# Query products ordered by input tile instead of by head pair at the start of a hybrid attention, pooling and MLP block

## The chip, the cores and the metric

The kernel runs on all 8 cores of one Trainium2 chip. Each core computes its own 256 of the 2048 frames (two sets of 128) and everything of the earlier frames that they need; the cores don't exchange data. The metric is the device time in microseconds of the slowest core.

## What is computed

One layer of a streaming encoder, in float32, over 16 meta tokens and 2048 frames of width 1024:

```
z = rmsnorm(h, norm1_g) @ w_in
q, k, v = z[..., :512], z[..., 512:1024], z[..., 1024:1536]     # 8 heads of 64
f_logit = z[..., 1536:1544] + b_f
u = z[..., 1544:]                                               # 512 pooled channels
a = forgetting_attention(q, k, v, f_logit)
p = multiscale_pool(u, w_pool, pool_scale)                      # trailing windows of 2, 4, 8, 16
h = h + concatenate([a, p]) @ w_out
up = causal_dwconv(rmsnorm(h, norm2_g) @ w_up, conv_w, conv_b)
h = h + (silu(gate) * val) @ w_down
y = rmsnorm(h, normf_g)
```

The part that matters here is the first one: the products of the core's own frames with the query and the pooling columns of w_in, and then the value products of all frames.

## The kernel before

**Split products.** TensorE multiplies pairs of rounded numbers: every operand is split into a high part, a rounded copy that ScalarE writes, and a low part, the difference, that VectorE writes. Each product is made of three matmuls (high by high, high by low, low by high). So a 128x128 tile of weights by a tile of the input costs three matmuls, and nothing of it can start before a transfer has landed, ScalarE has copied it, and VectorE has taken the difference.

**The first stage.** The core's own 292 columns (two sets of 128 with 2 frames of halo for the convolution and 16 for the pooling windows) stand in `xo_raw` as 8 input tiles of 128 channels. Query weights come as 4 slabs of 128x1024, one for each head pair m, with all 8 input tiles in it. `project` (L1448) does one slab after the other: 8 input tiles by three matmuls of 260 columns into one PSUM bank. Then come 4 slabs of pooling weights (u, 292 columns). The first two query slabs are loaded and split in halves (HALVED), the own columns in halves of 4 tiles. Ahead of all this TensorE runs 19 matmuls on a tile of ones, whose result nobody reads (WARM, L1652).

**Norm factors.** RMS norm is applied after the products, to the result. ScalarE squares the raw columns (`squares`), VectorE adds the squares of the tiles (`add_squares`), TensorE sums over the partitions with a tile of ones (`stats`, L1475), VectorE takes the mean (first half of `factors`, L1034), ScalarE the root (`roots`), VectorE the reciprocal (L1036). Part 0 is the core's own columns, part 1 the first block of 272 columns of all frames, parts 2 to 8 the next blocks of 256.

**Value products.** `values(b)` (L1478) makes units of 24 matmuls of 260 columns, each for one tile of 128 frames and one half of the value columns. Block 0 has six units: three tiles with the first half, then three with the second. Unit 0 waits for the low parts of value slabs 0 and 1, unit 3 for those of slabs 2 and 3 (`WV_lo`). Units from 4 on reuse a PSUM bank and wait until ScalarE has copied out the unit four before it (`values_out`, L742 and L744), which in turn waits for the factors of part 1 laid out by token (`token_factors`, L1047 and L1051).

**Queues.** Every engine runs its instructions in the order in which the program writes them; there is no scheduler. All loads go through one queue, that of SyncE, in the order of the text (L516 to L535). A load into a reused buffer waits there for the low part that was read from it, and holds up the loads behind it. VectorE's order around the value slabs 2 and 3 is: low parts of slabs 0 and 1, a copy-out of u, mean and reciprocal of part 1, `minus_ident`, the token factors, the next copy-out of u, and only then the low parts of slabs 2 and 3.

Of the kernel before, what the change touches and what calls it, by code (L numbers as in the profile page):

```python
# [18 lines left out]
ALU = mybir.AluOpType  # L19
# [6 lines left out]
P = 128  # L26
# [164 lines left out]
EARLY_ITEMS = 5  # L191
HALVED = 2
WARM = 19

# [34 lines left out]
def encoder_block(nc, i_, out):  # L229
    with ExitStack() as ctx:  # L230
# [3 lines left out]
        def sem(name):  # L234
            return ctx.enter_context(nc.semaphore(name))
# [100 lines left out]
        first_landed = [sem(f"first_landed{x}") for x in range(2 * HALVED)]  # L336
        first_hi, first_lo = sem("first_hi"), sem("first_lo")
        xo_landed, x_landed = ([sem(f"{n}{half}") for half in range(2)] for n in ("xo_landed", "x_landed"))
        xk_landed = [sem(f"xk_landed{s}") for s in range(KEY_RAW)]
# [90 lines left out]
        def used(i):  # L430

            kind, n = STREAM[i]
            return {"q": (proj_done, Q_UNIT + n + 1), "u": (proj_done, U_UNIT + n + 1), "pool": (map_done, GROUPS),
                    "out": (out_done, n + 1), "gate": (up_done, 2 * n + 1), "value": (up_done, 2 * n + 2),
                    "down": (dn_done, n + 1)}[kind]
# [27 lines left out]
        def _(sp):  # L463
# [14 lines left out]

            def load_own(half):
                k0, k1 = HALVES[half]  # L480
                sp.dma_start(xo_raw[:, k0:k1, :], i_["xq"][:, k0:k1, :]).then_inc(xo_landed[half], 16)

# [35 lines left out]
            load_first(0, 0)  # L518
            load_own(1)
            load_first(0, 1)  # L520
            for half in range(2):
                load_first(1, half)
            sp.dma_start(small[:, gains.stop:], i_["small"][:, gains.stop:]).then_inc(small_landed, 16)
            for i in range(HALVED, AT["u", 2]):
                load_weights(i)
            load_x(0, 0)
            load_x(0, 1)
            for i in range(AT["u", 2], AT["k", 0]):
                load_weights(i)
# [137 lines left out]
        def _(act):  # L667
# [24 lines left out]
            def landed(part, half):  # L692
                act.wait_ge(xo_landed[half] if part == 0 else x_landed[half], 16 * max(1, part))

# [108 lines left out]
            act.wait_ge(gains_landed, 16)  # L803
            x_hi(0, 0)
            first_split_hi(0, 0)
            x_hi(0, 1)
            first_split_hi(0, 1)
            for half in range(2):
                first_split_hi(1, half)
            act.wait_ge(small_landed, 16)  # L810
            split_hi(AT["q", 2])
            squares(0, 0)
            squares(0, 1)
            split_hi(AT["q", 3])
            split_hi(AT["u", 0])
            split_hi(AT["u", 1])
            roots(0)
            x_hi(1, 0)
            x_hi(1, 1)
            split_hi(AT["u", 2])  # L820
            squares(1, 0)
            squares(1, 1)
            split_hi(AT["u", 3])
            split_hi(AT["v", 0])
            split_hi(AT["v", 1])
            roots(1)
# [168 lines left out]
        def _(dve):  # L995
# [16 lines left out]
            def key_x_lo(x):  # L1012
# [4 lines left out]
                                               ALU.mult, ALU.subtract).then_inc(xklo_done, 1)  # L1017

            def add_squares(part):
                _, _, xq, cols, _ = normed(part)  # L1020
                n = cols.stop - cols.start
                dve.wait_ge(sq_done, 2 * (part + 1))
                for step, half in enumerate((4, 2, 1)[0:adds(part)]):
                    if step:
                        dve.wait_ge(add_done, adds_through(part - 1) + step)
                    nc.vector.tensor_tensor(xq[:, 0:half, 0:n], xq[:, 0:half, 0:n], xq[:, half:2 * half, 0:n],
                                            ALU.add).then_inc(add_done, 1)

            def factors(part):

                factor = normed(part)[4]
                n = normed(part)[3].stop - normed(part)[3].start
                dve.wait_ge(stats_done, part + 1)
                nc.vector.tensor_scalar(factor, stat_ps[:, 0:n], 1.0 / D, EPS, ALU.mult, ALU.add).then_inc(mean_done, 1)  # L1034
                dve.wait_ge(root_done, part + 1)
                nc.vector.reciprocal(factor, factor).then_inc(rstd_done, 1)  # L1036
# [107 lines left out]
            dve.wait_ge(gains_landed, 16)  # L1144
            x_lo(0, 0)
            first_split_lo(0, 0)
            x_lo(0, 1)
            first_split_lo(0, 1)
            for half in range(2):
                first_split_lo(1, half)  # L1150
            dve.wait_ge(small_landed, 16)
            split_lo(AT["q", 2])
            add_squares(0)
            split_lo(AT["q", 3])
            split_lo(AT["u", 0])
            split_lo(AT["u", 1])
            factors(0)
            queries_out(0)
            x_lo(1, 0)
            queries_out(1)  # L1160
            x_lo(1, 1)
            queries_out(2)
            split_lo(AT["u", 2])
            queries_out(3)
            split_lo(AT["u", 3])
            add_squares(1)
            pools_out(0)
            split_lo(AT["v", 0])
            split_lo(AT["v", 1])
            pools_out(1)  # L1170
            factors(1)
            dve.wait_ge(consts, 6)
# [6 lines left out]
            for b in range(BLOCKS):  # L1179
                if b:  # L1180
                    factors(b + 1)
                    token_factors(b)
                if b + 1 < BLOCKS:
                    x_lo(b + 2, 0)
                    x_lo(b + 2, 1)
                    add_squares(b + 2)
                    if 2 <= b < 6:
                        split_lo(AT["k", b - 2])
# [249 lines left out]
        def _(pe):  # L1438
            def split_products(dst, w, w0, moving, ks, first=True, last=True):
# [6 lines left out]
                return mm  # L1446

            def project(u, i, c0):  # L1448

                w, w0 = weights(i)  # L1450
                if i >= HALVED:
                    pe.wait_ge(*lo_sem(i))
                if u >= 6:

                    pe.wait_ge(proj_out, u - 5)
                for k in range(KT):
                    if u < HALVED and k in (HALVES[0][0], HALVES[1][0]):
                        pe.wait_ge(first_lo, 2 * u + 1 + k // HALVES[1][0])
                    if u == 0:
                        pe.wait_ge(xlo_done, k + 1)  # L1460
                    mm = split_products(sets(own_ps[u % 6][:, 0:SETS * (SU - c0)]), w, w0,
                                        lambda b, k: sets(xo.part(b)[:, k, :])[:, :, c0:SU], [k], k == 0, k == KT - 1)
                mm.then_inc(proj_done, 1)
# [14 lines left out]
            def values(b):  # L1478
                pe.wait_ge(xlo_done, KT * (b + 2))
                for v in range(units_before(b), units_before(b + 1)):  # L1480
                    t, e = V_UNITS[v]
                    if t == 0:
                        for i in (2 * e, 2 * e + 1):
                            pe.wait_ge(*lo_sem(AT["v", i]))
                    if v >= 4:
                        pe.wait_ge(v_out, v - 3)
                    else:
                        pe.wait_ge(proj_out, v + 3)
                    x, cols = tile_cols(t)
# [159 lines left out]

            pe.wait_ge(ones_set, 1)  # L1650
            for _ in range(WARM):
                nc.tensor.matmul(turn_ps[:, 0:P], ones[:, :], ones[:, :], start=True, stop=True)  # L1652
            pe.wait_ge(consts, 6)
            pe.wait_ge(ones_set, 8)
            for m in range(PAIRS):
                project(Q_UNIT + m, AT["q", m], REACH)
                if m == 2:
                    stats(0)
            for g in range(GROUPS):
                project(U_UNIT + g, AT["u", g], 0)  # L1660
            stats(1)
            for b in range(BLOCKS):
# [101 lines left out]
def host(inputs):  # L1764
# [10 lines left out]
    def channel_tiles(w):  # L1775
# [6 lines left out]
    shared = {  # L1782
        "w_k": channel_tiles(w_in[:, AW:2 * AW]), "w_q": channel_tiles(w_in[:, 0:AW]),
        "w_u": channel_tiles(w_in[:, o_p:]),
# [58 lines left out]
```

## Time and profile before

| | |
|---|---|
| runs, us | 563.69 (median), 563.49, 593.14 |
| profiled execution, us | 559.18 |
| its span on the slowest core (core 2), us | 557.5 |
| spans of cores 0 to 7, us | 554.4, 557.1, 557.5, 556.8, 555.8, 555.9, 553.8, 556.5 |
| PE busy | 543.3 us, 97% of the span |
| DVE, ACT, POOL busy | 403.6, 309.5, 80.1 us |
| moved by DMA | 71.66 MB, mean 129 GB/s |

PE is TensorE, DVE VectorE, ACT ScalarE, POOL GpSimd, SPq the queue of SyncE. The span is the time from the first to the last instruction of a core. The profiled execution took 1.7 us more than its span, and the median of the runs is 4.5 us above the profiled execution. All rows below are of this one execution, of core 2 where no other core is named.

### The profile page before, as it was taken

How to read it: one execution, taken by the hardware profiler on the slowest of the kernel's cores; microseconds unless marked ns; L12 is line 12 of the kernel's file. 1: busy time of each engine (PE TensorE's matmuls, PEld its weight loads, DVE VectorE, ACT ScalarE, POOL GpSimd, SP SyncE). 2: the span in 40 equal slices, each digit the busy share in tenths (PEclk: the TensorE clock that was granted, in tenths of full speed). 3: DMA queues.
4: the chain of work that ended last, by engine and by line, in shares of the span. 5: the costliest groups of instructions: out<-in, count | busy, mean ns of one | idle time of the engine just before them, and what ended most of it. 6: DMA issues, size and time to landing. Idle time of an engine off the chain costs nothing.

```text
span 557.5 us, 10269 instructions; the slowest of 8 cores (553.8 to 557.5 us)
## 1 busy us (share of the span) xinstructions
PE 543.3 (97%) x3874; PEld 520.1 (93%) x3874; DVE 403.6 (72%) x752; ACT 309.5 (56%) x608; POOL 80.1 (14%) x62
## 2 busy tenths in 40 slices
PE   6999999999999999999999999999999999999994
PEld 5999999999999999999999989999999999999993
DVE  3788577886376545466667765979899988898862
ACT  5656567773765231077878766663345434434434
POOL 1000000001794001054555320000000000000000
PEclk9899999999999999999999999999999999999998
DMA  8962245452353430311322174737577765655402
GB/s 227 322 196 58 81 127 108 121 138 48 75 139 94 122 73 9 87 40 40 83 71 43 36 189 127 216 119 216 170 213 194 208 184 180 185 188 186 155 1 75
DMA packets 28528, 71.66 MB, mean 129 GB/s; under 512 B 2752, under 2 KB 15168, under 8 KB 27840
## 3 DMA queue, kind: packets, MB, share of 16 engines
q1 hardware_dynamic: 28480, 71.01, 45.5%
q8 instruction: 31, 0.51, 0.4%
q14 instruction: 17, 0.14, 0.1%
HBM read 65.72 MB, written 1.05 MB: 120 GB/s over the span
## 4 chain that ended last, share of the span: by engine, by line
PE 95%; DMA 2%; DVE 1%; ACT 1%; SPq 0%; issue 0%; DVEq 0%; ACTq 0%
PE bank L1443 47%; PE bank L1493 18%; PE bank L1734 10%; PE bank L1616 8%; PE bank L1607 3%; PE bank L1560 3%; PE bank L1606 3%; DMA xo_raw<-in_xq 2%; PE bank L1577 1%; PE bank L1475 1%; PE bank L1544 1%; PE bank L1746 1%; PE bank L1570 1%; PE bank L1590 0%; DVE xo_lo L1008 0%; ACT h L971 0%
## 5 line engine op out<-in xcount | busy, mean ns | idle before, releaser
L1493 PE MATMUL bank<-WV_hi,xT_hi 128*128 128x260 f32 x272 | 78.4, 288 | 0.0
L1493 PE MATMUL bank<-WV_hi,xT_lo 128*128 128x260 f32 x272 | 76.9, 283 | 0.0
L1493 PE MATMUL bank<-WV_lo,xT_hi 128*128 128x260 f32 x272 | 76.7, 282 | 0.0
L772 ACT ACTIVATE prob<-bank,gate 128x260 f32<-128x260 f32 (+3 forms) x136 | 55.2, 423 | 37.3 <-PE bank L1607 16.3
L1616 PE MATMUL bank<-prob,V 128*65 128x260 f32 (+3 forms) x272 | 68.0, 333 | 0.0
L1443 PE MATMUL bank<-xk_hi,WK_hi 128*128 128x416 f32 (+1 forms) x160 | 56.6, 354 | 0.0
L1443 PE MATMUL bank<-xk_lo,WK_hi 128*128 128x416 f32 (+1 forms) x160 | 55.6, 347 | 0.0
L1443 PE MATMUL bank<-xk_hi,WK_lo 128*128 128x416 f32 (+1 forms) x160 | 55.5, 347 | 0.0
L1493 PEld LDWEIGHTS bank<-WV_hi,xT_hi 128*128 128x128 f32 x272 | 51.2, 188 | 0.2
L1493 PEld LDWEIGHTS bank<-WV_lo,xT_hi 128*128 128x128 f32 x272 | 51.1, 188 | 0.2
L1493 PEld LDWEIGHTS bank<-WV_hi,xT_lo 128*128 128x128 f32 x272 | 51.2, 188 | 0.0
L1606 PE MATMUL bank<-Q,K 128*128 128x260 f32 (+3 forms) x136 | 46.4, 342 | 0.0
L1560 PE MATMUL bank<-Q,K 128*128 128x260 f32 (+3 forms) x136 | 44.9, 335 | 0.0
L727 ACT ACTIVATE xk_hi<-raw,small 128x416 fp32r<-128x416 f32 (+1 forms) x40 | 24.9, 639 | 34.4 <-PE bank L1443 21.4
L1343 DVE SCALAR_TENSOR_TENSOR cv<-up,small,cv 128x256 f32<-128x256 f32 x84 | 40.6, 485 | 2.9
L1016 DVE SCALAR_TENSOR_TENSOR xk_lo<-raw,small,xk_hi 128x416 fp32r<-128x416 f32 (+1 forms) x40 | 27.5, 714 | 19.5 <-ACT xk_hi L727 19.4
L1443 PE MATMUL bank<-xg_hi,slot_a_hi 128*128 128x260 f32 x136 | 38.8, 285 | 0.0
L1443 PE MATMUL bank<-xg_lo,slot_a_hi 128*128 128x260 f32 x136 | 38.5, 283 | 0.0
L1443 PE MATMUL bank<-xg_hi,slot_a_lo 128*128 128x260 f32 x136 | 38.3, 281 | 0.0
L1607 PE MATMUL bank<-Q,K 128*128 128x260 f32 (+3 forms) x136 | 37.9, 279 | 0.0
L960 ACT ACTIVATE hid_hi<-cv 128x256 fp32r<-128x256 f32 x21 | 8.8, 418 | 50.7 <-DVE cv L1354 50.7
L604 POOL TENSOR_TENSOR K<-K 64x2064 fp32r<-64x2064 f32 x7 | 32.3, 4617 | 31.0 <-ACT K L763 30.9
(248 smaller groups left out, 1627.4 us busy)
## 6 DMA issues: line engine op xcount, KB each, us to landing
raw_late<-in_w_gate SPq DMA_DIRECT2D x21, 512.0 KB, 4.6
raw_late<-in_w_value SPq DMA_DIRECT2D x21, 512.0 KB, 4.7
raw_late<-in_w_down SPq DMA_DIRECT2D x21, 512.0 KB, 4.5
x_raw<-in_xb SPq DMA_DIRECT2D x14, 512.0 KB, 5.4
raw<-in_xk SPq DMA_DIRECT2D x32, 208.0 KB, 3.4
K<-K SPq DMA_DIRECT2D x8, 516.0 KB, 4.2
raw_late<-in_w_out SPq DMA_DIRECT2D x5, 512.0 KB, 5.9
raw_first<-in_w_u SPq DMA_DIRECT2D x4, 512.0 KB, 13.8
```

The lines of the kernel that those rows point to most:

```text
L604: nc.gpsimd.tensor_tensor(K1[h % 2][rows, :], K32[rows, h // 2, :], K2[h % 2][rows, :].bitcast(F32), ALU.subtract).then_inc(klo_done, 1)
L727: nc.scalar.activation(to.hi[:, 0:n], key_raw(x), ACT.Copy, scale=const("g1", k)).then_inc(xkhi_done, 1)
L772: nc.scalar.activation(prob[s % PROBS][:, c0:QN], score_ps[s % 3][:, c0:QN], ACT.Exp, scale=SCALE, bias=gate[:, n, h:h + 1]).then_inc(exp_ ...
L1016: nc.vector.scalar_tensor_tensor(to.lo[:, 0:n], key_raw(x), const("g1", k), to.hi[:, 0:n].bitcast(F32), ALU.mult, ALU.subtract).then_inc(x ...
L1343: nc.vector.scalar_tensor_tensor(sets(to[:, :]), sets(up[w][:, :])[:, :, tap:SET + tap], t[tap], sets(to[:, :]), ALU.mult, ALU.add).then_i ...
L1443: mm = nc.tensor.matmul(dst, w.part(a)[:, w0 + k * P:w0 + (k + 1) * P], moving(b, k), start=first and x == 0 and y == 0, stop=last and x = ...
L1493: mm = nc.tensor.matmul(v_ps[v % 4][:, 0:VH], x.part(a)[:, k, cols], WV.part(c)[:, w0:w0 + VH], start=k == 0 and y == 0, stop=k == KT - 1 ...
L1560: mm = nc.tensor.matmul(ps[:, c0:QN], K2[h % 2][:, k0:k0 + P], Q2[:, h, c0:QN], start=True, stop=True)
L1606: nc.tensor.matmul(ps[:, c0:QN], K2[h % 2][:, k0:k0 + P], Q2[:, h, c0:QN], start=True, stop=False)
L1607: mm = nc.tensor.matmul(ps[:, c0:QN], K1[h % 2][:, k0:k0 + P], Q1[:, h, c0:QN], start=False, stop=True)
L1616: nc.tensor.matmul(o_ps[h % 2][0:VD, c0:QN], V32[:, n, h, :], prob[s % PROBS][:, c0:QN], start=n == 0, stop=True, skip_group_check=True).t ...
L1734: mm = nc.tensor.matmul(y_ps[n][:, :], hid[j % 2].part(a)[:, t * SET:(t + 1) * SET], w.part(b)[:, c * HALF:(c + 1) * HALF], start=False, s ...
```

## The change

It does six things.

1. Query weights are laid out anew on the host: a slab holds two input tiles and all 512 query columns. `queries()` takes the place of four calls of `project`: for each of the 8 input tiles k it does the 4 head pairs by three matmuls, into four PSUM banks at once. It waits for the own tile k and for slab k//2.
2. The own columns are loaded in four quarters of two tiles (`load_own`), each ahead of the slab with the same tiles, and ScalarE and VectorE split them in that order (`own_hi`, `own_lo`). Only the first query slab is loaded and split in halves.
3. All four pooling slabs and the second piece of `small` are loaded ahead of the first block of all frames (`load_x(0, ...)`), and split ahead of it.
4. The 19 matmuls on ones are gone.
5. `factors` is divided in `means` and `factors`, and the adding of the squares of part 1 stands behind the low parts of value slabs 0 and 1.
6. `stats(1)` stands inside `values(0)`, after its first two units, instead of ahead of it; the squares of part 0 are taken in two steps between the splits, and `stats(0)` comes after all queries instead of after three of four.

The numbers of matmuls of each kind, of bytes loaded and of splits stay what they were, but for the 19. The core of the diff:

```diff
-HALVED = 2
-WARM = 19
+HALVED = 1
...
             load_own(0)
             load_first(0, 0)
-            load_own(1)
             load_first(0, 1)
-            for half in range(2):
-                load_first(1, half)
+            for g in range(1, KT // 2):
+                load_own(g)
+                load_weights(AT["q", g])
+            for i in range(AT["u", 0], AT["v", 0]):
+                load_weights(i)
             sp.dma_start(small[:, gains.stop:], i_["small"][:, gains.stop:]).then_inc(small_landed, 16)
-            for i in range(HALVED, AT["u", 2]):
-                load_weights(i)
             load_x(0, 0)
             load_x(0, 1)
-            for i in range(AT["u", 2], AT["k", 0]):
+            for i in range(AT["v", 0], AT["k", 0]):
                 load_weights(i)
...
+            def own_hi(g):
+                act.wait_ge(xo_landed[g], 16)
+                for k in (2 * g, 2 * g + 1):
+                    nc.scalar.activation(xo.hi[:, k, :], xo_raw[:, k, :], ACT.Copy, scale=const("g1", k)) \
+                        .then_inc(xhi_done, 1)
...
             pools_out(0)
             split_lo(AT["v", 0])
             split_lo(AT["v", 1])
+            add_squares(1)
             pools_out(1)
+            means(1)
             factors(1)
...
+            def queries():
+
+                for k in range(KT):
+                    i = AT["q", k // 2]
+                    w, _ = weights(i)
+                    if i < HALVED:
+                        pe.wait_ge(first_lo, k + 1)
+                    else:
+                        pe.wait_ge(*lo_sem(i))
+                    pe.wait_ge(xlo_done, k + 1)
+                    for m in range(PAIRS):
+                        w0 = k % 2 * AW + m * P
+                        for y, (a, b) in enumerate(PASSES):
+                            mm = nc.tensor.matmul(sets(own_ps[Q_UNIT + m][:, 0:QN]), w.part(a)[:, w0:w0 + P],
+                                                  sets(xo.part(b)[:, k, :])[:, :, REACH:SU], start=k == 0 and y == 0,
+                                                  stop=k == KT - 1 and y == 2)
...
                 for v in range(units_before(b), units_before(b + 1)):
+                    if v == 2:
+                        stats(1)
...
-            pe.wait_ge(ones_set, 1)
-            for _ in range(WARM):
-                nc.tensor.matmul(turn_ps[:, 0:P], ones[:, :], ones[:, :], start=True, stop=True)
             pe.wait_ge(consts, 6)
             pe.wait_ge(ones_set, 8)
-            for m in range(PAIRS):
-                project(Q_UNIT + m, AT["q", m], REACH)
-                if m == 2:
-                    stats(0)
+            queries()
+            stats(0)
             for g in range(GROUPS):
                 project(U_UNIT + g, AT["u", g], 0)
-            stats(1)
```

The queue of SyncE at its start, before (`in_xq` are the own columns, `in_x` the first block of all frames, `raw` and `raw_first` the eight buffers of raw weights; the size is that of one load):

```order
L516 DMA small<-in_small 128x8
L481 DMA xo_raw<-in_xq 128x1168
L512 DMA raw<-in_w_q 128x512
L481 DMA xo_raw<-in_xq 128x1168
L512 DMA raw<-in_w_q 128x512 x3
L523 DMA small<-in_small 128x230
L477 DMA raw_first<-in_w_q 128x1024 x2
L477 DMA raw_first<-in_w_u 128x1024 x2
L491 DMA x_raw<-in_x 128x1088 x2
L477 DMA raw_first<-in_w_u 128x1024 x2
```

and now:

```order
L515 DMA small<-in_small 128x8
L480 DMA xo_raw<-in_xq 128x584
L511 DMA raw<-in_w_q 128x512 x2
L480 DMA xo_raw<-in_xq 128x584
L477 DMA raw<-in_w_q 128x1024
L480 DMA xo_raw<-in_xq 128x584
L477 DMA raw_first<-in_w_q 128x1024
L480 DMA xo_raw<-in_xq 128x584
L477 DMA raw_first<-in_w_q 128x1024
L477 DMA raw_first<-in_w_u 128x1024 x4
L524 DMA small<-in_small 128x230
L490 DMA x_raw<-in_x 128x1088 x2
```

Own columns and query slabs now alternate, and the first block of all frames moved behind two more pooling slabs.

ScalarE from its first cast to the pooling slabs, before:

```order
L714 ACTIVATE xo_hi<-xo_raw,small 128x292 x4
L801 ACTIVATE first_hi<-raw 128x512
L714 ACTIVATE xo_hi<-xo_raw,small 128x292 x4
L801 ACTIVATE first_hi<-raw 128x512 x3
L689 ACTIVATE first_hi<-raw_first 128x1024
L703 ACTIVATE xo_sq<-xo_raw 128x1168 x2
L689 ACTIVATE first_hi<-raw_first 128x1024 x3
```

and now:

```order
L701 ACTIVATE xo_hi<-xo_raw,small 128x292 x2
L810 ACTIVATE first_hi<-raw 128x512 x2
L701 ACTIVATE xo_hi<-xo_raw,small 128x292 x2
L688 ACTIVATE first_hi<-raw 128x1024
L701 ACTIVATE xo_hi<-xo_raw,small 128x292 x2
L688 ACTIVATE first_hi<-raw_first 128x1024
L712 ACTIVATE xo_sq<-xo_raw 128x1168
L701 ACTIVATE xo_hi<-xo_raw,small 128x292 x2
L688 ACTIVATE first_hi<-raw_first 128x1024
L712 ACTIVATE xo_sq<-xo_raw 128x1168
L688 ACTIVATE first_hi<-raw_first 128x1024 x3
```

The two squares moved: the first stands between the third and the fourth quarter, the second behind the last query slab.

TensorE where the values begin (`x_sq` by `ones` is `stats(1)`), before:

```order
L1443 MATMUL bank<-xo_lo,first_hi 128x292
L1443 MATMUL bank<-xo_hi,first_lo 128x292
L1475 MATMUL bank<-x_sq,ones 128x272 x2
L1493 MATMUL bank<-WV_hi,xT_hi 128x260
L1493 MATMUL bank<-WV_lo,xT_hi 128x260
```

and now:

```order
L1536 MATMUL bank<-WV_lo,xT_hi 128x260
L1536 MATMUL bank<-WV_hi,xT_lo 128x260
L1516 MATMUL bank<-x_sq,ones 128x272 x2
L1536 MATMUL bank<-WV_hi,xT_hi 128x260
L1536 MATMUL bank<-WV_lo,xT_hi 128x260
```

The sum over the partitions now has 48 value matmuls ahead of it, and 24 instead of 72 between it and unit 3. The order of VectorE between the mean of part 1 and the low parts of value slabs 2 and 3 is the same before and now.

## Rows read from the trace of the kernel before

**Rows 1.** Page, part 4: share of the chain that ended last, by engine
```profile
PE 95%; DMA 2%; DVE 1%; ACT 1%; SPq 0%; issue 0%; DVEq 0%; ACTq 0%
```

**Rows 2.** Waits of PE, whole span: us in total, times, longest
```profile
PE bank L1443 <- DVE first_lo L1141: 5.2, 2, 3.4
```

**Rows 3.** Chain that ended last, 0 to 60 us: start, length, what
```profile
2.18 9.46 DMA xo_raw<-in_xq
...
14.79 9.31 PE bank L1443 x60
24.09 0.98 PE bank L1475 x4
25.07 15.83 PE bank L1443 x120
40.90 0.92 PE bank L1475 x4
41.82 17.32 PE bank L1493 x144
```

**Rows 4.** Timeline of SPq: start and length of issue of single loads
```profile
4.33 1.54 SPq L512 DMA_DIRECT2D raw<-in_w_q  x1
6.69 0.71 SPq L477 DMA_DIRECT2D raw_first<-in_w_q  x1
7.45 0.75 SPq L477 DMA_DIRECT2D raw_first<-in_w_q  x1
```

**Rows 5.** DMA view of the same three loads: KB, us from issue to landing
```profile
raw<-in_w_q SPq DMA_DIRECT2D x1, 256.0 KB, 9.3
raw_first<-in_w_q SPq DMA_DIRECT2D x1, 512.0 KB, 8.5
raw_first<-in_w_q SPq DMA_DIRECT2D x1, 512.0 KB, 9.8
```

**Rows 6.** Timeline of ACT and DVE, 11 to 21 us: start, length, what, idle before
```profile
11.66 1.82 ACT L714 ACTIVATE xo_hi<-xo_raw,small 128x292 fp32r<-128x292 f32 x4 [1.80 <-DMA xo_raw<-in_xq]
16.23 2.23 ACT L703 ACTIVATE xo_sq<-xo_raw 128x1168 f32<-128x1168 f32 x2
18.37 1.99 ACT L689 ACTIVATE first_hi<-raw_first 128x1024 fp32r<-128x1024 f32 x2
18.49 2.17 DVE L1026 TENSOR_TENSOR xo_sq<-xo_sq 128x1168 f32<-128x1168 f32 x2 [0.83 <-ACT xo_sq L703]
```

**Rows 7.** Timeline of DVE, 35 to 50 us
```profile
35.02 2.04 DVE L1026 TENSOR_TENSOR x_sq<-x_sq 128x1088 f32<-128x1088 f32 x2
37.35 2.38 DVE L1000 TENSOR_TENSOR WV_lo<-raw,WV_hi 128x1040 fp32r<-128x1040 f32 x2
41.86 0.44 DVE L1034 TENSOR_SCALAR rstd<-bank 128x272 f32<-128x272 f32 x1 [1.75 <-PE bank L1475]
42.80 1.85 DVE L1036 RECIPROCAL rstd<-rstd 128x272 f32<-128x272 f32 x1 [0.50 <-ACT rstd L732]
46.50 2.38 DVE L1000 TENSOR_TENSOR WV_lo<-raw_first,WV_hi 128x1040 fp32r<-128x1040 f32 x2
```

**Rows 8.** Timeline of ACT: end of the first unit's copy-out
```profile
50.05 0.25 ACT L744 ACTIVATE fz<-bank,rstd_tok 128x4 f32<-128x4 f32 x1
```

**Rows 9.** Windows of PE: length, busy (matmuls), granted clock, DMA share, GB/s
```profile
2.00:5.00 3.00, 3.00 (x16) 1.00 0.91 188
5.00:7.00 2.00, 2.00 (x20) 1.00 0.91 202
12.00:18.00 6.00, 4.21 (x20) 0.50 1.01 336
```

**Rows 10.** The same window on core 0
```profile
12.00:18.00 6.00, 4.12 (x34) 1.00 0.98 336
```

**Rows 11.** Chain of core 0, the same 60 matmuls
```profile
13.92 7.59 PE bank L1443 x60
```

**Rows 12.** Timeline of PE: the first query matmul, with the idle time before it
```profile
10.86 0.36 PE L1443 MATMUL bank<-xo_hi,first_hi 128*128 128x260 f32 x1 [3.37 <-DVE first_lo L1141]
```

**Rows 13.** Chain of core 3: landing of its third query slab
```profile
6.35 10.06 DMA raw_first<-in_w_q
```

More of the change, by code:

```diff
@@ L336, in encoder_block @@
         first_landed = [sem(f"first_landed{x}") for x in range(2 * HALVED)]
-        first_hi, first_lo = sem("first_hi"), sem("first_lo")
-        xo_landed, x_landed = ([sem(f"{n}{half}") for half in range(2)] for n in ("xo_landed", "x_landed"))
+        first_hi, first_lo, q_used = sem("first_hi"), sem("first_lo"), sem("q_used")
+        xo_landed, x_landed = ([sem(f"{n}{part}") for part in range(parts)]
+                               for n, parts in (("xo_landed", KT // 2), ("x_landed", 2)))
         xk_landed = [sem(f"xk_landed{s}") for s in range(KEY_RAW)]
@@ L432, in used @@
             kind, n = STREAM[i]
-            return {"q": (proj_done, Q_UNIT + n + 1), "u": (proj_done, U_UNIT + n + 1), "pool": (map_done, GROUPS),
+            return {"q": (q_used, n + 1) if n < KT // 2 - 1 else (proj_done, Q_UNIT + PAIRS), "u": (proj_done, U_UNIT + n + 1), "pool": (map_done, GROUPS),
                     "out": (out_done, n + 1), "gate": (up_done, 2 * n + 1), "value": (up_done, 2 * n + 2),
@@ L477, in load_weights, with load_own @@
                 sp.dma_start(raw[s][:, 0:width(i)], i_["w_" + kind][n]).then_inc(raw_landed[s], 16)
-            def load_own(half):
-                k0, k1 = HALVES[half]
-                sp.dma_start(xo_raw[:, k0:k1, :], i_["xq"][:, k0:k1, :]).then_inc(xo_landed[half], 16)
+            def load_own(g):
+                sp.dma_start(xo_raw[:, 2 * g:2 * g + 2, :], i_["xq"][:, 2 * g:2 * g + 2, :]).then_inc(xo_landed[g], 16)
             def load_x(b, half):
@@ L692, in landed @@
             def landed(part, half):
-                act.wait_ge(xo_landed[half] if part == 0 else x_landed[half], 16 * max(1, part))
+                if part:
+                    act.wait_ge(x_landed[half], 16 * part)
+                else:
+                    for g in (2 * half, 2 * half + 1):
+                        act.wait_ge(xo_landed[g], 16)
+            def own_hi(g):
+                act.wait_ge(xo_landed[g], 16)
+                for k in (2 * g, 2 * g + 1):
+                    nc.scalar.activation(xo.hi[:, k, :], xo_raw[:, k, :], ACT.Copy, scale=const("g1", k)) \
+                        .then_inc(xhi_done, 1)
             def squares(part, half):
@@ L803, in _ @@
             act.wait_ge(gains_landed, 16)
-            x_hi(0, 0)
+            own_hi(0)
             first_split_hi(0, 0)
-            x_hi(0, 1)
             first_split_hi(0, 1)
-            for half in range(2):
-                first_split_hi(1, half)
-            act.wait_ge(small_landed, 16)
+            own_hi(1)
+            split_hi(AT["q", 1])
+            own_hi(2)
             split_hi(AT["q", 2])
             squares(0, 0)
+            own_hi(3)
+            split_hi(AT["q", 3])
             squares(0, 1)
-            split_hi(AT["q", 3])
             split_hi(AT["u", 0])
             split_hi(AT["u", 1])
+            split_hi(AT["u", 2])
             roots(0)
+            split_hi(AT["u", 3])
+            act.wait_ge(small_landed, 16)
             x_hi(1, 0)
             x_hi(1, 1)
-            split_hi(AT["u", 2])
+            split_hi(AT["v", 0])
+            split_hi(AT["v", 1])
             squares(1, 0)
             squares(1, 1)
-            split_hi(AT["u", 3])
-            split_hi(AT["v", 0])
-            split_hi(AT["v", 1])
             roots(1)
@@ L1017, in key_x_lo, with own_lo @@
                                                ALU.mult, ALU.subtract).then_inc(xklo_done, 1)
+            def own_lo(g):
+                for k in (2 * g, 2 * g + 1):
+                    dve.wait_ge(xhi_done, k + 1)
+                    nc.vector.scalar_tensor_tensor(xo.lo[:, k, :], xo_raw[:, k, :], const("g1", k),
+                                                   xo.hi[:, k, :].bitcast(F32), ALU.mult, ALU.subtract) \
+                        .then_inc(xlo_done, 1)
             def add_squares(part):
@@ L1027, in add_squares, with means @@
                                             ALU.add).then_inc(add_done, 1)
-            def factors(part):
+            def means(part):
                 factor = normed(part)[4]
@@ L1034, in factors @@
                 nc.vector.tensor_scalar(factor, stat_ps[:, 0:n], 1.0 / D, EPS, ALU.mult, ALU.add).then_inc(mean_done, 1)
+            def factors(part):
+                factor = normed(part)[4]
                 dve.wait_ge(root_done, part + 1)
@@ L1144, in _ @@
             dve.wait_ge(gains_landed, 16)
-            x_lo(0, 0)
+            own_lo(0)
             first_split_lo(0, 0)
-            x_lo(0, 1)
             first_split_lo(0, 1)
-            for half in range(2):
-                first_split_lo(1, half)
-            dve.wait_ge(small_landed, 16)
+            own_lo(1)
+            split_lo(AT["q", 1])
+            own_lo(2)
             split_lo(AT["q", 2])
-            add_squares(0)
+            own_lo(3)
             split_lo(AT["q", 3])
             split_lo(AT["u", 0])
+            add_squares(0)
             split_lo(AT["u", 1])
+            means(0)
+            split_lo(AT["u", 2])
             factors(0)
             queries_out(0)
-            x_lo(1, 0)
             queries_out(1)
-            x_lo(1, 1)
             queries_out(2)
-            split_lo(AT["u", 2])
             queries_out(3)
             split_lo(AT["u", 3])
-            add_squares(1)
+            dve.wait_ge(small_landed, 16)
+            x_lo(1, 0)
+            x_lo(1, 1)
             pools_out(0)
@@ L1180, in _ @@
                 if b:
+                    means(b + 1)
                     factors(b + 1)
@@ L1446, in split_products @@
                 return mm
+            def queries():
[4 more added lines that the diff above has]
+                        pe.wait_ge(first_lo, k + 1)
+                    else:
+                        pe.wait_ge(*lo_sem(i))
[6 more added lines that the diff above has]
+                                                  stop=k == KT - 1 and y == 2)
+                        if k == KT - 1:
+                            mm.then_inc(proj_done, 1)
+                    if k % 2 and k < KT - 1:
+                        mm.then_inc(q_used, 1)
             def project(u, i, c0):
                 w, w0 = weights(i)
-                if i >= HALVED:
-                    pe.wait_ge(*lo_sem(i))
+                pe.wait_ge(*lo_sem(i))
                 if u >= 6:
@@ L1456, in project @@
                 for k in range(KT):
[L1457 to L1460, printed above, removed]
                     mm = split_products(sets(own_ps[u % 6][:, 0:SETS * (SU - c0)]), w, w0,
@@ L1782, in host @@
     shared = {
-        "w_k": channel_tiles(w_in[:, AW:2 * AW]), "w_q": channel_tiles(w_in[:, 0:AW]),
+        "w_k": channel_tiles(w_in[:, AW:2 * AW]),
+        "w_q": w_in[:, 0:AW].reshape(KT // 2, 2, P, AW).transpose(0, 2, 1, 3).reshape(KT // 2, P, 2 * AW),
         "w_u": channel_tiles(w_in[:, o_p:]),
```

## The prediction

> **What bounds the kernel now.** I read the page's chain first: 95% of what ended last is PE [rows 1]. Then the waits of PE over the whole span: but for the start-up it waited for one thing only, 5.2 us in two pieces for the low part of the first query slab [rows 2]. From 14.79 us on PE never waits. So the change can act in one way alone: by the moment at which PE gets through the stage that it touches, and by any new wait. The chain of the first 60 us gives the marks [rows 3]: the second half of the own columns lands at 2.18 + 9.46 = 11.64; PE runs without a break from 14.79; sum of squares at 24.09 (0.98); pooling products end at 40.90; `stats(1)` 0.92; values from 41.82. Value matmuls come every 17.32/144 = 0.1203 us, so unit 3 (72 matmuls on) starts at 41.82 + 8.66 = 50.5. Query matmuls of 260 columns take the same, so the 96 pooling ones in the 15.83 us take (15.83 - 24 x 0.1203)/96 = 0.1348. What follows unit 3 is PE work that doesn't change (507.0 us to the end), so I forecast the start of unit 3.
>
> **Loads.** All go through one queue and land in order, so a load's landing is set by the KiB up to its end. Before, 1428 KiB are in at 11.64 (second half of the own columns), 2196 at 4.33 + 9.3 = 13.6 (fourth half slab), 2823 at 6.69 + 8.5 = 15.2 (third slab), 3335 at 7.45 + 9.8 = 17.25 (fourth) [rows 3 to 5]. In the new order slab 1 is complete at 1612 KiB, slab 2 at 2416, the last quarter at 2708, slab 3 at 3220. Read off between those marks: 12.1, 14.2, 14.9 and 16.8 us. The total up to the value slabs is the same, so those land as before.
>
> **Queries, PE's side.** PE can take tiles 2 and 3 once slab 1 is split: 12.1, plus a 1024 cast of 1.99/2 = 1.0 [rows 6] and its low part, 2.38/2 = 1.2 [rows 7]: 14.4. The 24 matmuls of tiles 0 and 1 need about 5.2 us at half rate and fit before that if they start by 9.2; before, the first began at 10.86 behind four casts [rows 12], now two casts and smaller loads precede it, so I take 9. From 14.4, 72 matmuls take 8.7 at full rate (23.1), and some 2 us more if the clock stays low till 18.7.
>
> **Queries, ScalarE's and VectorE's side.** This ends later. From slab 2's landing, 14.2, ScalarE does: cast 1.0, first square 2.23/2 = 1.1, two tiles of the last quarter 1.82/2 = 0.9, slab 3 1.0, second square 1.1, first pooling slab 1.0 [rows 6]: 20.3. VectorE then takes that slab's low part (1.2) ahead of the adding of squares (2.17) [rows 6, 7]: 23.7. `stats(0)` waits for it: 23.7 + 0.98 = 24.7, pooling products 96 x 0.1348 = 12.9: they end at 37.6, where before they ended at 40.90 [rows 3]. That is the gain, 3.3 us, and 0.9 more since `stats(1)` is not ahead of the values.
>
> **Is unit 0 ready at 37.6?** Before, from the end of `stats(0)` at 25.07 to the low part of value slab 1 at 37.35 + 2.38 = 39.73, VectorE needed 14.7 us, with 2.04 for squares that now come later [rows 3, 7]: 12.6 for the same instructions, so 24.7 + 12.6 = 37.3. Ready, with 0.3 to spare; the cover is thin, and each us that it slips counts in full.
>
> **The new wait.** `stats(1)` now ends after units 0 and 1: 37.6 + 48 x 0.1203 + 0.92 = 44.3. Unit 2 takes 2.9, and unit 3 is due at 47.2. But unit 3 needs value slabs 2 and 3, whose low parts stand on VectorE behind the mean of part 1, the root, the reciprocal (1.85), the token factors and a copy-out. Before, from that mean at 41.86 to the end of `WV_lo` at 46.50 + 2.38 = 48.88 passed 7.0 us [rows 7], hidden behind 8.7 us of units 0 to 2 (1.6 spare). Now one unit of 2.9 covers it: 44.3 + 7.0 = 51.3, so PE idles 4.1 us. Queued behind is all of PE. Unit 4 waits for ScalarE's first copy-out, which ended at 50.30, 8.4 after the mean [rows 8]: 52.7, before unit 4 is due at 54.2; nothing is lost there. Later blocks hang on the same chain and had the time of 72 matmuls more.
>
> So unit 3 starts at 51.3 against 50.5: core 2 loses 0.8 us. Gain 4.2, given back 5.0 (4.1 and the moved 0.92). Other cores differ: core 3's third slab lands at 6.35 + 10.06 = 16.4, 1.2 later than core 2's [rows 13], so its chain gives 1.2 more, from a span 0.7 shorter. I add 0.7 for the slowest of eight.
>
 After the 19 it sat idle 3.37 us [rows 12], and from 12 to 18 us the granted clock was 0.50: 20 matmuls [rows 9]. Core 0 kept 1.00 and did 34 [rows 10]. The spell cost core 2 9.31 against 7.59 us for the same 60 matmuls, 1.7 us [rows 3, 11]. The 19 warm-up matmuls were thus wasted on the very core that decides, and their removal costs nothing there. But a wait of 4.1 us between values is longer than the idle that did this, and I expect one such spell behind it: 1.7 us; from below nothing (the level holds, as on core 0), from above two spells' worth, 3.4.
> The Trainium skill ("TensorE: Matmul & The Clock Gate", Part 1) says that the throttled state is the default and that activity lifts it. By that rule dropping the 19 speaks against the change, since the queries now begin at 1.2 GHz. This trace agrees in the slow start of the 19; as far as it goes the lost time lies in front of slab 1's landing. The rival with the slow clock prices the rest.
>
> **Sum:** 0.8 + 0.7 + 1.7 = 3.2 us on the slowest core. Span 557.5 becomes 560.7, the profiled 559.18 becomes 562.4, and the median of the runs shown, 563.69 (4.5 above the profiled execution), becomes 566.9.
>
> **Rivals.**
> *Faster.* Quarters land sooner. Between 2 and 7 us the transfers made 188 to 202 GB/s, later 336 [rows 9]. If the new order ran nearer the later rate, slab 2 could land 2 us earlier; the whole chain up to the 51.3 moves with it, and if the clock holds too, unit 3 starts at 49.3: -1.2, and with 0.3 for the other cores -0.9: 562.8. It decides from slab 2 landing before 13.4. Against it: the rate rose with time, not with the size of a load, and the clock fell on core 2 after a shorter idle. Chance 0.08.
> *Stall without the slow spell.* 0.8 + 0.7 = 1.5: 565.2. For it speaks core 0, which sat through waits too. Chance 0.15.
> *No effect.* The stall eats exactly the gain, other cores have room: 564. Chance 0.05.
> *Slow clock.* Without the 19 and with gaps at each slab the clock stays low through the queries; till 18.7, 19 of the 72 matmuls are done, the other 53 end at 25.1 in place of the 23.7 that the squares allow: +1.4; with two spells' worth behind the stall (3.4), 0.8 + 0.7 + 1.4 + 3.4 = 6.3: 570.0. Chance 0.17.
> *Forecast,* 565.8 to 568.3: chance 0.55.
>
> **Numbers.** The likeliest is 566.9. The range, 564.3 to 570.1, leaves out the faster case, no effect and the tail of the slow clock. Within 2% is 11 us each way, about what a measurement of this kernel can tell from no change; the whole touched stage is 41 us and PE is busy for most of it, so a gain over 11 is out of reach, and a loss over 11 would need several such stalls: faster 0.01, within 0.97, slower 0.02.
>
> **What would show it.** No ones-matmuls; PE starting near 9 us, waiting for slab 1 until about 14.4; `stats(0)` near 23.7, released by the adding of squares; pooling products ending near 37.6; a wait of PE on `WV_lo` of about 4 us in block 0, at about 47 to 51; granted clock 0.50 in the us behind it; no other wait. It is wrong if that wait is under 2 us, if unit 0 waits for `WV_lo`, or if slab 2 lands outside 13.4 to 15.5.

## The result, and the profile after

The changed kernel takes 567.0 us (median of 20 runs), the kernel before 563.59 on the same occasions: ratio 1.006, 95% interval 1.0048 to 1.0072. It is slower by 0.6%, within 2%. The forecast was 566.9, range 564.3 to 570.1. The profiled execution took 566.52 us, its span 564.7 on core 2, again the slowest; the ratios below leave out executions in which some cores ran at a lowered clock for a long stretch.

Waits of PE over the whole span, changed kernel, core 2 (total us, times, longest), where before had 5.2 us for `first_lo` [rows 2]:

```profile
PE bank L1486 <- DVE first_lo L1162: 9.1, 1, 9.1
PE bank L1536 <- DVE WV_lo L1010: 4.3, 1, 4.3
```

The start-up wait is one piece now: PE has nothing to do until its first query matmul. The only other wait is 0.2 us far behind this stage (L1633). The second line is the new one, and the chain that ended last (start, length, what) shows how it comes about; it answers to [rows 3]:

```profile
9.11 14.07 PE bank L1486 x96
...
23.21 1.49 PE bank L1516 x4
24.70 13.82 PE bank L1468 x96
38.52 5.76 PE bank L1536 x48
44.28 0.93 PE bank L1516 x4
...
45.24 0.45 DVE rstd L1051
...
45.71 0.44 ACT rstd L741
...
49.59 0.37 DVE u L1083
49.95 2.31 DVE WV_lo L1010 x2
...
52.36 11.10 PE bank L1536 x72
```

The pooling products end at 38.52 (before 40.90). After two value units `stats(1)` runs, then the chain leaves PE: mean, root, reciprocal, token factors, a copy-out, the two `WV_lo` splits. That takes 45.21 to 52.27, and PE had one unit of 2.9 us to put under it. Behind the wait 72 matmuls take 11.10 us; before, 144 took 17.32 [rows 3], half of it 8.66.

Windows of PE (length, busy with count, granted clock, DMA share, GB/s):

```profile
20.00:23.00 3.00, 3.00 (x24) 0.81 1.01 331
47.00:50.00 3.00, 1.08 (x9) 1.00 0.01 3
50.00:53.00 3.00, 0.64 (x3) 0.57 0.00 0
53.00:56.00 3.00, 3.00 (x16) 0.50 0.05 9
56.00:59.00 3.00, 3.00 (x22) 0.79 1.02 271
59.00:62.00 3.00, 3.00 (x28) 1.00 0.72 226
...
360.00:372.00 12.00, 12.00 (x93) 0.81 0.61 217
412.00:424.00 12.00, 12.00 (x78) 0.82 0.71 215
```

Two things are to be read here. Between 50 and 59 the granted clock falls to its lower level, 1.2 GHz, as in [rows 9] behind the earlier idle. And it stands at 0.81 in three other places, from some 18.5 to 33.6 us and around 366 and 419, where PE was busy throughout; the kernel before had 1.00 there (101 matmuls instead of 93 in the same 12 us):

```profile
360.00:372.00 12.00, 12.00 (x101) 1.00 0.59 176
```

**Where the 7.2 us between the two spans lie.** Unit 5 ends at 63.46 instead of 41.82 + 17.32 = 59.14: 4.3 us. The remaining 2.9 (564.7 - 63.46 = 501.2 against 557.5 - 59.14 = 498.4) lie behind the touched stage, where the two other stretches at 0.81 are; in the run with the ones below, which has none, that part takes 561.5 - 62.85 = 498.7. Of the 4.3, the first such stretch made the pooling products 13.82 instead of the 12.9 worked out before, and `stats(0)` 1.49 us instead of the 1.25 that it takes below at a clock of 1.00 when it also waits for the squares: 1.2 together. What the change itself did in this execution is 4.3 - 1.2 = 3.1 us.

The timed difference is 3.4. The timed runs of before lie 4.4 above its own profiled execution, and no clock was recorded for them, so the two figures can't be matched more closely.

The 0.81 stretch is not the cause of the loss. The changed kernel was profiled twice more on other chips, and in the second of these executions the clock of cores 2, 3, 6 and 7 was 1.00 in this stage. Core 2 (window, then chain):

```profile
18.00:24.00 6.00, 6.00 (x48) 1.00 1.00 312
```
```profile
24.02 12.88 PE bank L1468 x96
36.89 5.76 PE bank L1536 x48
...
50.73 11.04 PE bank L1536 x72
```

The wait on `WV_lo` is 4.3 us on each of the four. Their pooling products end between 36.9 and 37.95, unit 3 starts between 50.7 and 51.8, and their spans are 559.3 to 561.0, against 557.5 for the slowest core of before.

### The profile page after: what moved, and what is told of

It is laid out like the page before. It is cut to its first block, busy times and chain, and to the rows that moved or that the text cites. A ratio compares the mean times of both kernels' runs of the same rounds, so it can differ in the third digit from the quotient of the medians.

```text
span 564.7 us, 10200 instructions; the slowest of 8 cores (560.7 to 564.7 us)
## 1 busy us (share of the span) xinstructions
PE 543.6 (96%) x3836; PEld 520.5 (92%) x3836; DVE 404.5 (72%) x751; ACT 310.0 (55%) x607; POOL 80.1 (14%) x62
## 4 chain that ended last, share of the span: by engine, by line
PE 95%; DVE 1%; DMA 1%; ACT 1%; issue 1%; SPq 0%; DVEq 0%; ACTq 0%
PE bank L1468 45%; PE bank L1536 17%; PE bank L1771 10%; PE bank L1659 8%; PE bank L1650 3%; PE bank L1603 3%; PE bank L1649 3%; PE bank L1486 2%; DMA raw<-in_w_q 1%; PE bank L1516 1%; PE bank L1620 1%; PE bank L1587 1%; PE bank L1783 1%; PE bank L1613 1%; DVE WV_lo L1010 0%
## 5 line engine op out<-in xcount | busy, mean ns | idle before, releaser
L1536 PE MATMUL bank<-WV_hi,xT_hi 128*128 128x260 f32 x272 | 79.6, 293 | 4.3 <-DVE WV_lo L1010 4.3
L1536 PEld LDWEIGHTS bank<-WV_lo,xT_hi 128*128 128x128 f32 x272 | 52.3, 192 | 0.2
L1468 PE MATMUL bank<-xg_lo,slot_d_hi 128*128 128x260 f32 x128 | 36.4, 285 | 0.0
## 6 DMA issues: line engine op xcount, KB each, us to landing
raw_first<-in_w_u SPq DMA_DIRECT2D x4, 512.0 KB, 12.7
```

The costliest lines, as they stand in the source:

```text
L1468: mm = nc.tensor.matmul(dst, w.part(a)[:, w0 + k * P:w0 + (k + 1) * P], moving(b, k), start=first and x == 0 and y == 0, stop=last and x = ...
```

## The experiments

Each is compared with the kernel before, run beside it on the same chip.

**The moved `stats(1)` alone, in the kernel before.** All of the new loads and the new query order are absent.

```diff
                 for v in range(units_before(b), units_before(b + 1)):
+                    if v == 2:
+                        stats(1)
...
-            stats(1)
```

> The kernel before with one part of the change alone: the sum of squares of part 1 behind the first two value units. My theory: it ends at 40.9 + 5.8 + 0.9 = 47.6 us, the low parts of slabs 2 and 3 7.0 later at 54.6, unit 3 started at 50.5 before: 4.1 us later, plus 1.7 us of slow clock: 569.4 us, ratio 1.010. Rival (VectorE and ScalarE have slack in the old order that takes it up): 564 us, ratio 1.001.

Measured: 565.97 us, ratio 1.0123 (1.0108 to 1.0138), +6.8 us. Waits and windows of its slowest core:

```profile
PE bank L1495 <- DVE WV_lo L1000: 4.3, 1, 4.3
```
```profile
52.00:55.00 3.00, 0.00 (x0) 0.97 0.00 0
55.00:58.00 3.00, 2.39 (x11) 0.50 0.00 0
58.00:61.00 3.00, 3.00 (x16) 0.50 0.79 140
```

The wait and the slow clock appear in the old kernel as soon as this one step is made. It costs 1 us more than expected, as the low level held for up to 6.8 us (on other cores 3.4): the 72 matmuls took up to 11.4 us where 8.66 + 1.7 was expected.

**The changed kernel with `stats(1)` back in its old place.**

```diff
-                    if v == 2:
-                        stats(1)
...
             for g in range(GROUPS):
                 project(U_UNIT + g, AT["u", g], 0)
+            stats(1)
```

> The changed kernel with the sum of squares of part 1 back ahead of value unit 0; all else stays. My theory (the wait of PE before unit 3 and the slow clock behind it eat the gain): the sum ends near 39.8 us, the low parts of value slabs 2 and 3 near 46.9, unit 3 is due at 48.4, so PE doesn't wait there and the clock doesn't fall; 4.0 us of start plus 1.7 us of clock come back: about 561.3 us, ratio to the kernel before 0.996. Rival (the new order of loads and queries itself costs, or the stretch at a clock of 0.81 from 18 to 35 us does): 565 us or more, ratio at or above 1.002.

Measured: 557.65 us, ratio 0.9973 (0.9962 to 0.9984). No wait on `WV_lo`; instead one of 1.2 for the squares of part 1, and then all values without a break (waits, then chain):

```profile
PE bank L1516 <- DVE x_sq L1043: 1.4, 2, 1.2
```
```profile
39.16 1.19 PE bank L1516 x4
40.35 17.31 PE bank L1534 x144
```

The change without the moved `stats(1)` is thus faster by 1.5 us (values from 40.35, before 41.82), and moving `stats(1)` turns that into a loss. The expected 0.996 lies just outside the interval; the wait for the squares, whose adding now stands behind the low parts of value slabs 0 and 1, was not in the expectation.

**The changed kernel with the splits taken out from behind the factors.** `stats(1)` stays where the change put it, but ScalarE and VectorE split value slabs 2 and 3 ahead of root and mean.

```diff
-            roots(1)
...
+            roots(1)
...
+            split_lo(AT["v", 2])
+            split_lo(AT["v", 3])
             pools_out(1)
             means(1)
             factors(1)
...
-            split_lo(AT["v", 2])
-            split_lo(AT["v", 3])
```

> The changed kernel with the splits of value slabs 2 and 3 moved ahead of root and mean of part 1, on ScalarE and on VectorE; the sum of squares stays behind two units. My theory: unit 3 no longer waits (its slab is split by 42 us); the next link of the chain, the first copy-out, ends near 51.7 where unit 4 is due at 51.0, a wait of 0.7 us, too short for the clock to fall. About 561.7 us, ratio 0.997. Rival (the wait only moves to unit 4 at nearly full length, since the token factors are as late as before): 565 us, with a wait of PE on ScalarE of 3 us or more.

Measured: 557.02 us, ratio 0.9965 (0.9951 to 0.9978). The wait moves to the next thing on the chain, unit 4's bank, and is short; the clock stays at 1.00:

```profile
PE bank L1536 <- ACT fz L753: 0.8, 1, 0.8
```

So the place of `stats(1)` is not bad in itself. What costs is that two splits which need no factor stand behind the factors in VectorE's queue.

**The wait filled with matmuls.** Between units 2 and 3 of the changed kernel PE multiplies a tile of ones; nobody reads the result.

```diff
+                    if v == 3:
+                        for _ in range(19):
+                            nc.tensor.matmul(turn_ps[:, 0:P], ones[:, :], ones[:, :], start=True, stop=True)
```

> The changed kernel with 19 matmuls on ones (their result is not read) between value units 2 and 3, where PE now waits 4.3 us. They take about 3.8 us at the full clock, so the wait is filled and unit 3 starts when it did. My theory (the idle lets the clock fall, which costs 1.7 us): granted clock 1.00 behind unit 3, about 565.3 us, ratio 1.003. Rival (the slow spell costs nothing, since something else ends later, or it isn't the idle that brings it): 567.0, ratio 1.006.

Measured: 561.01 us, ratio 1.0035 (1.0022 to 1.0048). Chain, then window (each of the 19 matmuls leaves two records):

```profile
46.73 4.24 PE bank L1526 x38
...
51.00 8.91 PE bank L1539 x72
```
```profile
53.00:56.00 3.00, 3.00 (x27) 1.00 0.49 161
```

Unit 3 starts 13.9 us behind the end of the pooling products (37.14), as in the run with the ones below (37.42 to 51.26, 13.8), but its 72 matmuls take 8.91 instead of 11.10. Filling the wait, with no work gained, moves the kernel from 1.006 to 1.0035: the slow clock is worth 0.0025 x 560 = 1.4 us of the whole time, or 1.9 against the 1.0069 below (each ratio is good to 0.0013).

**The 19 matmuls on ones, both ways.** Taken out of the kernel before, and put back into the changed kernel ahead of `queries()`.

```diff
-            pe.wait_ge(ones_set, 1)
-            for _ in range(WARM):
-                nc.tensor.matmul(turn_ps[:, 0:P], ones[:, :], ones[:, :], start=True, stop=True)
```

> The kernel before without its 19 matmuls on ones. My theory (wasted on the slowest core, since the clock falls again before the queries): 0 to +0.5 us, ratio 1.000 to 1.001. Rival, by the rule that activity lifts the clock: without them every core works at half rate from its first product, where some kept the full rate before; the first burst of 12 then takes 1.2 us more and the next spell is as long everywhere: +1.7 us, ratio 1.003.

> The changed kernel with the 19 matmuls on ones ahead of its queries. My theory: from the landing of slab 1 on the sum of squares sets the time, not PE, so a warm start changes nothing: ratio 1.006 as without them, within 0.001. Rival (the queries at half rate end later than the squares): 1.4 us less, ratio 1.0035.

Measured: before without them 0.9999 (0.9985 to 1.0013); changed with them 563.23 us, 1.0069 (1.0054 to 1.0084). In the kernel before they cost and bring nothing that the interval of 0.8 us each way would show, and in the changed kernel they bring no gain. Without them too the queries of the kernel before met the slow spell on some cores and not on others: the 60 matmuls of [rows 3] took 9.5 to 9.7 us on cores 1, 5 and 7 and 7.6 on cores 0 and 6. The second run has no stretch at 0.81 on any core, and its chain on the slowest core (core 3) comes close to the forecast for core 2:

```profile
23.28 1.25 PE bank L1516 x4
24.54 12.89 PE bank L1468 x96
37.42 5.76 PE bank L1536 x48
43.19 0.93 PE bank L1516 x4
...
48.86 2.31 DVE WV_lo L1010 x2
...
51.26 11.59 PE bank L1536 x72
```

Pooling products end at 37.42 (forecast 37.6), unit 3 starts at 51.26 (51.3). Only the last line is off, 11.59 where 8.66 + 1.7 = 10.4 was forecast. With the ones the clock was up from the start, and PE did wait for slab 1, 0.9 us, and for the squares, 0.9 us:

```profile
PE bank L1486 <- DVE first_lo L1010: 0.9, 1, 0.9
PE bank L1516 <- DVE xo_sq L1043: 0.9, 1, 0.9
```

The head start was taken back by these two waits, hence no gain.

**`stats(1)` behind one unit, with the early splits.** The edit of the third experiment, and `if v == 1` for `if v == 2`: mean and root start 2.9 us sooner, so unit 4's bank comes free in time.

> The version with the sum of squares behind one value unit and the early splits, once more, since every run of it before stood at a granted clock of 0.94 over the whole span. Ratio 0.995 if the clock stays up: 3.3 us earlier pooling products, 0.9 of that for the moved sum taken back, plus the first value unit's cover. If the waits that it removes were hidden, 0.9965.

Measured: 573.09 us, but in each of its 8 executions four or six cores ran at 0.81 for some 160 us, so no ratio is given. Its other cores took 552.8 to 554.8 us, those of the changed kernel on the same chip 558.9 to 561.7, and those of before 554.2 to 557.9. An earlier run of this edit (573.54 us) and two repeats of the changed kernel (579.06 and 578.06) were disturbed in the same way; the wait on `WV_lo` stood in both repeats (4.0 us on cores at 0.81, 4.3 on the others) and was absent in the variant.

**The same, with the own columns in two loads instead of four.**

```diff
-                sp.dma_start(xo_raw[:, 2 * g:2 * g + 2, :], i_["xq"][:, 2 * g:2 * g + 2, :]).then_inc(xo_landed[g], 16)
+                if g % 2 == 0:
+                    sp.dma_start(xo_raw[:, 2 * g:2 * g + 4, :], i_["xq"][:, 2 * g:2 * g + 4, :]).then_inc(xo_landed[g], 16)
```

> The same version with the own columns loaded in halves again, the first ahead of slab 0, the second ahead of slab 2; the splits keep their order. Slab 1 is complete at the same 1612 KiB, slab 2 at 2708 in place of 2416. My theory (the chain from the landing of slab 2 sets the end of the stage): it lands 0.7 us later, and the kernel is 0.7 us slower than the version with quarters, ratio 0.9965 against 0.995. Rival (the first product sets it): it starts 1.5 us later or more, and the kernel is as much slower. Second rival: PE's own 96 matmuls set it, no difference.

Measured: 574.94 us, with cores at 0.81 in every execution. The undisturbed cores alone took 553.3 to 556.3 us, on average 1.0 more than those of the variant with quarters. That is near the 0.7 expected, as far as such a comparison goes; it doesn't tell the theory from the first rival, since the first product also starts 1 us later (10.35 on core 0, 9.35 on core 1 with quarters).

**The whole of it timed.** One unit, early splits, and the 19 matmuls on ones put back.

> The changed kernel with the sum over the partitions of part 1 behind one value unit, the splits of value slabs 2 and 3 ahead of the root and the mean of part 1, and the 19 matmuls on ones put back ahead of the queries (their result is read by nobody). Theory (the wait and the clock spell behind it ate the gain of the new order; the matmuls on ones cost and bring nothing): no wait of PE on WV_lo, the clock at 1.00 from 40 to 62 us, the same span as the kernel without the ones, whose cores took 552.8 to 554.8 us, so about 556.5 in all and a ratio of 0.995 (0.993 to 0.997) to the kernel before. Rival (the queries' head start is only had without the ones): ratio 0.999 or more.

Measured: 555.97 us against 559.27, ratio 0.9941 (0.9923 to 0.9958), spans 552.8 to 553.6. It beats both kernels. PE waits on nothing in the values, and the clock stays up. Core 4 (chain, then window):

```profile
37.02 2.89 PE bank L1536 x24
39.91 0.92 PE bank L1516 x4
40.82 14.43 PE bank L1536 x120
```
```profile
50.00:53.00 3.00, 3.00 (x27) 1.00 0.89 178
```

Unit 5 ends at 55.25, before at 59.14. The 3.9 us of that on PE arrive as 3.3 in the time (559.27 - 555.97).

## Why the prediction came out as it did

**The gain of the new order: mechanism right, near in size.** Forecast was a pooling end of 37.6, 3.3 us sooner. It was 37.42 in the run with ones, 36.9 to 37.95 on the undisturbed cores of the repeat, and 38.52 in the profile of the change, with the 0.81 stretch in it. What the text doesn't say is whose gain that is. Core 0, whose clock held in the queries before [rows 10], ended its pooling products there at 38.45:

```profile
22.50 15.95 PE bank L1443 x120
```

In the run with ones it ended them at 37.40, a gain of 1.0 instead of 3.3. So the larger part of the gain on core 2 is what had set it behind core 0: its 60 matmuls began at 14.79 instead of 13.92 and took 9.31 instead of 7.59 [rows 3, 11], and the new order takes both away.

**Loads: right to within a microsecond.** ScalarE's casts give the landings of slab 1 and slab 3 by the end of their idle time, and slab 2 in a cast with hardly any idle before it (timeline of ACT, changed kernel):

```profile
11.40 1.06 ACT L688 ACTIVATE first_hi<-raw 128x1024 fp32r<-128x1024 f32 x1 [1.07 <-DMA raw<-in_w_q]
13.44 1.06 ACT L688 ACTIVATE first_hi<-raw_first 128x1024 fp32r<-128x1024 f32 x1
16.74 1.06 ACT L688 ACTIVATE first_hi<-raw_first 128x1024 fp32r<-128x1024 f32 x1 [0.31 <-DMA raw_first<-in_w_q]
```

11.4, 13.4 and 16.7 against 12.1, 14.2 and 16.8. Slab 2 was issued at 4.07 and landed 9.3 us later (DMA view), at 13.37: on the edge of 13.4, below which the prediction said that it would be wrong. The chain behind that landing was sized well, 9.8 us to the added squares (23.16) where 23.7 - 14.2 = 9.5 was forecast; the landing was 0.8 off.

**Queries on PE: this step failed.** The prediction had PE wait for slab 1 until 14.4. It didn't wait: slab 1 was split at 12.49 + 1.22 = 13.71 (timeline of DVE), and the 24 matmuls ahead of it, 0.22 us apart until 12.7 and 0.12 from there on, lasted from 9.11 to 13.78. The prediction allowed them 5.2 us and took 9 as the start, which was right; it erred on the landing. That moved nothing at the end, since `stats(0)` hung on the squares as well: added at 20.99 + 2.17 = 23.16, with PE through at 23.18. On cores 0 and 5 PE waited for them, 0.5 and 0.2 us. "Released by the adding of squares, near 23.7" thus holds for some cores, on core 2 it was a tie.

**Unit 0: right that it is ready, wrong in its spare time.**

```profile
34.41 2.38 DVE L1010 TENSOR_TENSOR WV_lo<-raw,WV_hi 128x1040 fp32r<-128x1040 f32 x2
45.24 0.44 DVE L1051 TENSOR_SCALAR rstd<-bank 128x272 f32<-128x272 f32 x1 [6.11 <-PE bank L1516]
49.87 2.38 DVE L1010 TENSOR_TENSOR WV_lo<-raw_first,WV_hi 128x1040 fp32r<-128x1040 f32 x2
```

Ready at 36.8, used at 38.52: 1.7 spare instead of 0.3, of which 0.9 is only PE's slower pooling.

**The new wait: right.** Forecast 4.1, measured 4.3 on every core. From the mean to the end of the second `WV_lo` passed 52.25 - 45.24 = 7.0 us, the figure taken from before. Unit 4 didn't wait, as forecast: its copy-out was done at 53.66, 1.6 before 24 matmuls at full rate would have been through (52.36 + 2.89). The one-step experiments show that this wait is the cause: with it in the kernel before 1.0123, without it in the changed one 0.9973 and 0.9965.

**The spell of slow clock: there, mis-sized.** Forecast 1.7 us for one spell; on core 2 the 72 matmuls took 11.10 - 8.66 = 2.4 more, on core 3 of the run with ones 2.9. The low level lasted 6.8 us on five cores and 3.4 on three (0, 3 and 6). The cost lies between the one spell's worth that was taken (1.7) and the upper bound of two (3.4). The single price, from [rows 3, 11], was that of a spell whose first part had passed while PE still waited: the low level held from 12 us [rows 9], and the 60 matmuls began at 14.79.

**The 0.7 for the slowest of eight: not seen.** Core 2 was the slowest again, and core 3, for which the term was made, ended 0.9 below it; its third slab landed at 4.06 + 8.8 = 12.9, before core 2's. By the prediction's own figures the term was 1.2 - 0.7 = 0.5, and 0.7 was added. This term was too high by 0.7 and the spell too low by 0.7 (2.4 against 1.7). That the sum of 3.2 came out at 3.4 is thus partly luck: two errors cancel.

**The 19 matmuls on ones: right.** Their removal from the kernel before cost nothing (0.9999), and putting them back gained nothing (1.0069 with, 1.006 without).

**Rivals.** "Faster" had its own deciding point, slab 2 before 13.4, and reached it by a hair (13.37), but that is 0.8 us sooner than forecast and not 2, and it didn't get the clock that it needed as well. "Stall without the slow spell" (565.2, +1.5) is what the filled wait made of it: 1.0035, +2. "Slow clock" was nearer than the forecast in the cost behind the wait (3.4, measured 2.4 to 2.9), but its first half, queries that end late by the low level, didn't happen. "No effect" (564) is outside the interval, 1.0048 to 1.0072.

## What to carry to other kernels

When an instruction is moved back in one engine's queue, follow the chain that starts from it through the other engines, and count what work of the first engine still lies over that chain. Here 7.0 us hung on one sum over the partitions; three units of 2.9 covered them, one didn't, and the fix was not to undo the move but to take two splits, which need nothing of that chain, out from behind it. A wait of a few microseconds on TensorE should be priced with the half-rate stretch behind it, another 1.4 to 2.9 us here, and with its longer length rather than its shorter.

## What the hardware did that was not expected

- **A granted clock of 0.81 with TensorE busy**, from some 18.5 us on, on all eight cores of the profiled execution. 96 pooling matmuls, about two thirds of them in it, took 13.82 us on core 2, 12.89 with the clock up. The Trainium skill ("TensorE: Matmul & The Clock Gate", Part 1) knows a third level, 13 of 16 pulses, that comes with three busy cores of a die and stays while they are busy. The level agrees with these rows (0.81); that it stays does not, as this one ended after some 15 us on cores 0 to 3 and some 8 on cores 4 to 7, with all cores at work.
- **The same level for some 160 us, from 18 to 20 us on, on two to eight cores at a time.** A core that has it takes about 16 us longer (571.1 against 554.6 in one execution). On two chips some cores had a clock so lowered in all of 33 executions of the changed kernel and its variants with `stats(1)` behind one unit, all without the ones; the changed kernel took 578 to 579 us in all 11 of its own there, and the kernel before 559 to 560 in 16 of 28. With the ones put back the stretch came in none of 10 (6 on one of those two chips, 4 on another). But the kernel before, which has the ones too, had it in 12 of 28 on those two chips; on the first of them it came in 10 of 17 with the ones and in 10 of 14 without. And the early variants of the changed kernel without ones, on a fourth chip, had it in 1 of 19. Whether the matmuls on ones keep it away from the new order is open: the counts of the changed kernel suggest it, those of the kernel before don't. It would matter more than all else here.
- **A load's rate rises during the first microseconds** with smaller loads too: 107 GB/s from 2 to 5 us, 209 from 5 to 7, over 300 from 8 on in the changed kernel.
